# A two-layer decoder on 8 cores: each feed-forward in two passes over the tokens, and the sample's attention steps placed in the feed-forwards instead of in the prompt's attention

## What was changed

Each feed-forward is cut into two passes over tiles, (4, 0) and (1, 2, 3) in layer 0, (0, 1, 2) and (3, 4) in layer 1, so that each of its weights is loaded twice. Between the units of a pass (one tile of one weight block: 32 matmuls) stands a hook that does other work. The sample's keys, norm and queries go into pass 1 (the second of layer 0), with their weights in pieces of their own (`wS`). The slots, 146 as before, now stand at 43 units of pass 1, one in each of the 16 chunks of the prompt's keys and values, and at 47 units of pass 2, 40 of which hold two. None is left in the prompt's attention, its input projections or its memory attention. The sample's output projection stands at the end of pass 2. Passes 1 and 2 take five PSUM banks for the feed-forward instead of eight, the other two have eight. In pass 3 the outputs of tiles 0 to 2 are transposed and stored. TensorE's side of the diff, and the loads; VectorE and ScalarE have the same order:

```diff
-FT = ((4, 0, 1, 2, 3), (0, 1, 2, 4, 3))
+PASSES = ((0, (4, 0)), (0, (1, 2, 3)), (1, (0, 1, 2)), (1, (3, 4)))
+AT = ({4: 0, 0: 1}, {1: 1, 2: 2, 3: 3}, {0: 1, 1: 2, 2: 3}, {3: 1, 4: 0})
+NBLK = 11
+GUB = {}
+GUN = {}
+GUP = {}
+for p_ in range(4):
+    for blk_ in range(NBLK):
+        GUB[(p_, blk_)] = blk_ % (3 if p_ in (0, 3) else 2)
+for s_ in range(3):
+    of_ = [k_ for k_ in GUB if GUB[k_] == s_]
+    for n_, k_ in enumerate(of_):
+        GUN[k_] = n_ + 1
+        GUP[k_] = of_[n_ - 1] if n_ else None
+SLOTS = (range(0), range(9, 52), range(0, 47), range(0))
+TWICE = range(2, 42)
...
-    wgu = [sb("wgu%d" % i, [128, 8, 2, 256], BF16, a) for i in range(3)]
-    wdn = [sb("wdn%d" % i, [128, 4, D], BF16, a) for i in range(2)]
-    aT = [sb("aT%d" % i, [128, 4, n], BF16, a) for i, (_, n) in enumerate(TILES)]
+    wgu_a = [sb("wgu%d0" % i, [128, 8, 2, 256], BF16, a) for i in range(2)]
+    wdn_a = [sb("wdn%d0" % i, [128, 4, D], BF16, a) for i in range(2)]
+    aT = [sb("aT%d" % i, [128, 4, 512 if i else 128], BF16, a) for i in range(4)]
     sg = [sb("sg%d" % i, [128, 512], F32, a) for i in range(2)]
+    ktok_s = sb("ktok_s", [128, 512], F32, a)
+    kb16_s = sb("kb16_s", [128, 512], BF16, a)
+    ktmp_s = sb("ktmp_s", [128, 512], F32, [place["mvb0"]])
+    a = [R0]
+    wdn_b = [sb("wdn%d1" % i, [128, 4, D], BF16, a) for i in range(2)]
+    wgu_b = [sb("wgu%d1" % i, [128, 8, 2, 256], BF16, a) for i in range(2)]
+    wgu2 = sb("wgu2", [128, 8, 2, 256], BF16, [place["aT2"]])
+    WGU = (wgu_a + [wgu2], wgu_b + [wgu2])
+    WDN = (wdn_a, wdn_b)
...
+    wS = [sb("wS0", [128, 8, 512], BF16, [place["xn0"]]), sb("wS1", [128, 8, 512], BF16, [place["Vr1"]]),
+          sb("wS2", [128, 8, 512], BF16, [place["xn3"]])]
...
-                if l and i < 4 and c in (3, 5, 7):
-                    slot()
...
+        def ffn(p, hook):
+            l, tiles = PASSES[p]
+            banks = ALL if p in (1, 2) else WIDE
+            blk = u = 0
             for gi, (j0, nj) in enumerate(GROUPS):
                 for jb in range(nj // 2):
-                    s = blk % 3
-                    w.wait_ge(T.sem("wgu%d" % s), 32 * (((4, 4, 3)[s] if l else 0) + blk // 3 + 1))
-                    for k, i in enumerate(FT[l]):
+                    s = GUB[(p, blk)]
+                    for i in tiles:
+                        hook(u)
+                        u += 1
                         n = TILES[i][1]
-                        if blk == 0 and k + ahead < NT:
-                            norm(("ffn", l, FT[l][k + ahead]))
+                        w.wait_ge(T.sem("wgu%d" % s), 32 * GUN[(p, blk)])
                         for jj in range(2):
                             for half in range(2):
                                 key = ("gu", l, j0 + 2 * jb + jj, i, half)
-                                bk = B.take(WIDE, key)
+                                bk = B.take(banks, key)
                                 w.wait_ge(*B.empty(key))
                                 for kk in range(8):
                                     w.wait_ge(*T.at("xn", (("ffn", l, i), kk)))
-                                    mm = e.matmul(bk[:, 0:n], lhsT=wgu[s][:, kk, half, jj * 128:(jj + 1) * 128],
+                                    mm = e.matmul(bk[:, 0:n], lhsT=WGU[l][s][:, kk, half, jj * 128:(jj + 1) * 128],
                                                   rhs=xn[i][:, kk, :], start=kk == 0, stop=kk == 7)
                                 mm.then_inc(*B.full(key))
                     blk += 1
-                wd = wdn[gi % 2]
-                w.wait_ge(T.sem("wdn%d" % (gi % 2)), 16 * (l * 3 + gi // 2 + 1))
-                for k, i in enumerate(FT[l]):
+                wd = WDN[l][gi % 2]
+                for i in tiles:
+                    hook(u)
+                    u += 1
                     n = TILES[i][1]
-                    if gi == 5:
-                        hook(k)
+                    w.wait_ge(T.sem("wdn%d" % (gi % 2)), 16 * (p * 3 + gi // 2 + 1))
                     for c in range(8):
                         key = ("dn", l, gi, i, c)
-                        bk = B.take(WIDE, key)
+                        bk = B.take(banks, key)
                         w.wait_ge(*B.empty(key))
                         for jj in range(nj):
                             w.wait_ge(*B.drained(("gu", l, j0 + jj, i, 1)))
-                            mm = e.matmul(bk[:, 0:n], lhsT=wd[:, jj, c * 128:(c + 1) * 128], rhs=aT[i][:, jj, :],
+                            mm = e.matmul(bk[:, 0:n], lhsT=wd[:, jj, c * 128:(c + 1) * 128], rhs=aT[AT[p][i]][:, jj, :],
                                           start=jj == 0, stop=jj == nj - 1)
                         mm.then_inc(*B.full(key))
-            hook(NT)
+            hook(u)
...
+        def sample_chain(u):
+            if u == 1:
+                norm(("kv", 4))
+            elif u == 2:
+                project(4, 0)
+            elif u == 3:
+                norm(("mix", 1, 4))
+                keys(4, 0)
+            elif u in (5, 7):
+                sample_queries((u - 5) // 2)
+            if u in SLOTS[1]:
+                slot()
+
+        ffn(0, next_norms)
+        ffn(1, sample_chain)
...
             if t == 0:
                 norm(("kv", i))
-                slot()
             project(i, t)
-            if t:
-                slot()
-            keys(*KVCH[q - 1])
+            if q > 1:
+                keys(*KVCH[q - 1])
             slot()
...
                     mm.then_inc(*B.full(ka))
-                if k % 4 == 3:
-                    slot()
...
             if J == 3:
-                slot()
-                slot()
-                out_proj(1, 4)
                 norm(("ffn", 1, 0))
...
+        def sample_end(u):
+            if u < 2:
+                norm(("ffn", 1, u + 1))
+            if u in SLOTS[2]:
+                slot()
+            if u in TWICE:
+                slot()
+            if u in (48, 49):
+                out_proj(1, 4, range((u - 48) * 4, (u - 48) * 4 + 4))
+            elif u in (50, 51):
+                norm(("ffn", 1, u - 47))
+
+        def finish_rows(u):
+            if 2 <= u < 14:
+                outputs(OUTS[u - 2:u - 1])
+            elif u == 33:
+                outputs(OUTS[12:16])
+            elif u == 34:
+                outputs(OUTS[16:])
+
+        ffn(2, sample_end)
+        ffn(3, finish_rows)
...
         w = Eng(e)
@@ -1746,27 +1871,52 @@
                 e.dma_start(out=dst[:, half * 4:(half + 1) * 4, :],
                             in_=w_ap[half * 512:(half + 1) * 512, :].rearrange("(k p) n -> p k n", p=128)).then_inc(T.sem(name), 16)
 
-        def gu_weights(l, blk):
-            s = blk % 3
-            if blk >= 3:
-                w.wait_ge(*B.filled(("gu", l, 2 * blk - 5, FT[l][-1], 1)))
+        def gu_weights(p, blk):
+            l = PASSES[p][0]
+            s = GUB[(p, blk)]
+            before = GUP[(p, blk)]
+            if before is not None:
+                w.wait_ge(*B.filled(("gu", PASSES[before[0]][0], 2 * before[1] + 1, PASSES[before[0]][1][-1], 1)))
             for half in range(2):
                 c0 = half * DFF + blk * 256
-                e.dma_start(out=wgu[s][:, :, half, :],
+                e.dma_start(out=WGU[l][s][:, :, half, :],
                             in_=w_gu[l][:, c0:c0 + 256].rearrange("(k p) n -> p k n", p=128)).then_inc(T.sem("wgu%d" % s), 16)
 
-        def ffn_weights(l):
-            blk = 0
+        def dn_weights(p, gi):
+            l = PASSES[p][0]
+            j0, nj = GROUPS[gi]
+            if gi >= 2:
+                w.wait_ge(*B.filled(("dn", l, gi - 2, PASSES[p][1][-1], 7)))
+            elif p in (1, 3):
+                w.wait_ge(*B.filled(("dn", l, gi + 4, PASSES[p - 1][1][-1], 7)))
+            e.dma_start(out=WDN[l][gi % 2][:, 0:nj, :],
+                        in_=w_down[l][j0 * 128:(j0 + nj) * 128, :].rearrange("(j p) n -> p j n", p=128)).then_inc(T.sem("wdn%d" % (gi % 2)), 16)
+
+        def piece(k, src, c0):
+            e.dma_start(out=wS[k][:, :, :], in_=src[:, c0:c0 + 512].rearrange("(k p) n -> p k n", p=128)).then_inc(T.sem("ws%d" % k), 16)
+
+        def ffn_weights(p, hook):
+
+            deep = 3 if p in (0, 3) else 2
+            blk = u = 0
             for gi, (j0, nj) in enumerate(GROUPS):
-                if gi >= 2:
-                    w.wait_ge(*B.filled(("dn", l, gi - 2, FT[l][-1], 7)))
                 for jb in range(nj // 2):
-                    if blk >= 2:
-                        gu_weights(l, blk)
+                    for i in PASSES[p][1]:
+                        hook(u)
+                        u += 1
+                    if blk + deep < NBLK:
+                        gu_weights(p, blk + deep)
+                    elif p in (0, 2) and blk + 2 >= NBLK:
+                        gu_weights(p + 1, GUB[(p, blk)])
                     blk += 1
-                    if jb == 0:
-                        e.dma_start(out=wdn[gi % 2][:, 0:nj, :],
```

(163 more changed lines are left out.)

211 lines of the change are left out of this document (102 added, 109 removed).

## The computation

```python
def swiglu(x, w_gu, w_down):
    g, u = jnp.split(x @ w_gu, 2, axis=-1)        # w_gu (1024, 2 * 2816), w_down (2816, 1024)
    return (jax.nn.silu(g) * u) @ w_down
...
    for l in range(DEPTH):                        # DEPTH 2
        z = rmsnorm(h, g_mix[l]) @ w_in[l]
        z_tok, z_mem = z[..., :TOK_WIDTH], z[..., TOK_WIDTH:]
        if l < N_A:                               # layer 0: causal pooling
            tok, st = pool_mix(pool_prev[l], z_tok, w_pool[l], pool_scale[l])
        else:                                     # layer 1: forgetting attention, 8 heads of 64
            q = rmsnorm(z_tok.reshape(B, S, FOX_HEADS, FOX_HEAD_DIM), g_fox_q[l - N_A])
            tok = fox_attention(q, k_all, v_all, f_q, f_all, q_pos, k_pos).reshape(B, S, TOK_WIDTH)
        qm = rmsnorm(z_mem.reshape(B, S, MEM_HEADS, MEM_HEAD_DIM), g_mem_q[l])
        mo = mem_attention(qm, mem_k[l], mem_v[l]).reshape(B, S, MEM_WIDTH)
        h = h + jnp.concatenate([tok, mo], axis=-1) @ w_out[l]
        h = h + swiglu(rmsnorm(h, g_ffn[l]), w_gu[l], w_down[l])
        if l == N_A - 1:                          # shared keys, values and forget gates
            k_new, v_new, logf_new = shared_kv(h, g_kv, w_kv, g_fox_k, w_fg, b_fg)
```

## Baseline

| | before |
| --- | --- |
| median of 3 runs | 2509.62 us (2499.11 to 2510.42) |
| profiled execution, span of the slowest core | 2496.1 us |
| spans of the 8 cores | 2483.7 to 2496.1 us |
| PE busy | 2136.7 us (86%) |
| DVE busy | 984.2 us (39%) |
| ACT busy | 748.3 us (30%) |
| software DMA queue | 134.39 MB, 38.6% of 16 engines |
| mean granted TensorE clock, core 5 | 0.823 |

### Its profile

The page is one execution under the profiler, slowest core; times in us unless marked ns, Lnnn a source line. Parts: engine busy times, 40 slices in busy tenths (PEclk is TensorE's granted clock), DMA queues, the critical chain, the costliest instruction groups (busy, mean ns, idle before and its releaser), DMA issues.

```text
span 2496.1 us, 43264 instructions; the slowest of 8 cores (2483.7 to 2496.1 us)
## 1 busy us (share of the span) xinstructions
PE 2136.7 (86%) x15272; PEld 1121.6 (45%) x15272; DVE 984.2 (39%) x1970; ACT 748.3 (30%) x1527; POOL 403.3 (16%) x454
## 2 busy tenths in 40 slices
PE   3568889999999976666787978987998899999997
PEld 2323344444444433333353644553665444444444
DVE  2344445424433464444333242223222542443345
ACT  1244435111011032222444434444554511001101
POOL 0022220000000012221231322331332000000000
PEclk8688889999999977676758576568556999999998
DMA  9632324133211245545663644675866313223103
GB/s 208 143 51 43 43 35 60 19 50 51 31 21 26 35 69 96 99 86 90 103 98 45 100 70 69 98 102 65 116 100 92 51 18 51 35 24 45 26 1 144
DMA packets 130345, 168.90 MB, mean 68 GB/s; under 512 B 12140, under 2 KB 73708, under 8 KB 130139
## 3 DMA queue, kind: packets, MB, share of 16 engines
q0 software_dynamic: 115328, 134.39, 38.6%
q1 hardware_dynamic: 14811, 31.74, 3.6%
HBM read 278.90 MB, written 20.51 MB: 120 GB/s over the span
## 4 chain that ended last, share of the span: by engine, by line
PE 74%; ACT 8%; issue 7%; DVE 6%; DMA 3%; POOL 1%; DVEq 0%; ACTq 0%; SPq 0%; another core or an unknown queue 0%; POOLq 0%
PE bank L669 26%; PE bank L685 13%; PE bank L875 5%; PE bank L648 5%; PE bank L601 4%; PE bank L812 4%; PE bank L452 3%; PE bank L896 3%; PE bank L430 2%; PE bank L569 2%; ACT rstd L966 1%; DMA stg<-xp 1%; PE bank L879 1%; ACT sq L987 1%; ACT xn L977 1%
## 5 line engine op out<-in xcount | busy, mean ns | idle before, releaser
L669 PE MATMUL bank<-xn,wgu 128*128 128x512 bf16 (+1 forms) x3520 | 653.2, 347 | 2.8 <-DVE xn L1282 2.5
L669 PEld LDWEIGHTS bank<-xn,wgu 128*128 128x128 bf16 x3520 | 315.5, 98 | 337.3 <-issue 6.5
L1347 DVE TENSOR_TENSOR hT<-bank,hT 128x512 f32<-128x512 f32 (+1 forms) x560 | 326.6, 608 | 105.0 <-PE bank L648 46.7
L1067 ACT ACTIVATE sg<-bank 128x512 f32<-128x512 f32 (+1 forms) x220 | 117.1, 533 | 800.5 <-PE bank L669 797.4
L685 PE MATMUL bank<-aT,wdn 128*128 128x512 bf16 (+1 forms) x1760 | 331.2, 349 | 4.1 <-ACT stg L1269 3.2
L1436 DVE TENSOR_TENSOR aT<-bank,sg 128x512 bf16<-128x512 f32 (+1 forms) x220 | 133.9, 611 | 483.1 <-PE bank L669 481.9
L685 PEld LDWEIGHTS bank<-aT,wdn 128*128 128x128 bf16 x1760 | 157.6, 98 | 174.1 <-issue 12.5
L1800 POOL DMA_INDIRECT Vr<-cv,idx x128 | 122.2, 955 | 596.5 <-PE bank L572 334.6
L1241 ACT ACTIVATE PT<-bank,biasJ 128x512 bf16<-128x512 f32 (+1 forms) x320 | 188.0, 618 | 60.4 <-PE bank L896 19.9
L1378 DVE COPY KTg<-bank 128x1024 bf16<-128x1024 bf16 x144 | 99.1, 688 | 263.6 <-PE bank L601 256.8
L875 PE MATMUL bank<-qT,KTp 64*128 64x512 bf16 (+1 forms) x320 | 171.4, 539 | 0.0
(11 more groups left out here) (235 smaller groups left out, 2190.2 us busy)
## 6 DMA issues: line engine op xcount, KB each, us to landing
wgu<-w_gu POOLq DMA_DIRECT2D x44, 512.0 KB, 10.5
wdn<-w_down POOLq DMA_DIRECT2D x10, 1024.0 KB, 15.9
stg<-xp SPq DMA_DIRECT2D x16, 512.0 KB
y_p<-stg SPq DMA_DIRECT2D x16, 512.0 KB
wmkv<-w_mkv POOLq DMA_DIRECT2D x4, 1024.0 KB, 35.2
mks<-cmk POOLq DMA_DIRECT2D x16, 256.0 KB, 5.3
mvs<-cmv POOLq DMA_DIRECT2D x16, 256.0 KB, 4.1
vrp<-stg SPq DMA_DIRECT2D x16, 256.0 KB
```

What stands on the lines that cost most here:

```text
L669: mm = e.matmul(bk[:, 0:n], lhsT=wgu[s][:, kk, half, jj * 128:(jj + 1) * 128], rhs=xn[i][:, kk, :], start=kk == 0, stop=kk == 7)
L1347: e.tensor_tensor(out=hT[i][:, c, :], in0=B.t(key)[:, 0:n], in1=hT[i][:, c, :], op=ALU.add).then_inc(*B.drain(key))
```

## A guess before measuring

The prediction took TensorE to bound both feed-forwards at clock 1.00 and to be busy in the attention at 0.50. Costs of 308 us less 336 us given made -28 us: 2480 us, range 2400 to 2570.

## On the chip

Slower: a run takes 1.4% more time than it did.

| | before | changed |
| --- | --- | --- |
| time; in brackets the lowest and highest of four runs | 2504.36 us (2496.68 to 2510.42) | 2538.2 us, the mean of 2535.91 and 2540.51 us (2535.91 to 2662.84) |
| ratio | | 1.0135, 95% interval 1.0082 to 1.0187 |
| span of core 5 in the profile | 2496.1 us | 2539.0 us |
| PE, DVE, ACT busy | 2136.7, 984.2, 748.3 us | 2109.8, 982.2, 916.2 us |
| software DMA queue | 134.39 MB, 38.6% | 175.29 MB, 49.1% |

In two of the four runs of the changed kernel one die ran at a lower clock; they are left out of the ratio. The change makes the kernel 1.35% slower, although the mean clock is higher and TensorE is busy for 27 us less.

A forecast was written before the change was run, and what follows sets the result against it.

The forecast's parts named there:

- the price of the second step at the 40 doubled places of pass 2: Feed-forward, pass 2: a slot takes 1.1 us, and the second waits about 1.5 us for the first's scores, 60 us for 40.
- the strongest way to the other side: Pass 2: gaps of doubled slots and full queues lower the clock, dense matmuls pay double; about 2560 us, chance of slower 0.34.
- A slot costs 1.1 us in a feed-forward: Both feed-forwards: 130 slots taken in, at twice the attention's clock an estimated 1.1 us each, 143 us added.
- Taking the steps out of the attention gives 186 us: Prompt's attention: 80 slots between blocks give 146 us at clock 0.50; 34 in projections and memory attention about 40 us.
- The keys and values: Prompt's keys and values: the 16 slots that leave them give about 45 us.
- Hiding the sample's keys and queries gives 85 us: Sample's keys and queries: a chain of some 85 us goes behind the feed-forward's matmuls, where its work costs 30 us.
- 75 us of waits for weights and gathers: Passes 0, 2 and 3: DMA nearly full with steps and twice-loaded weights, so 75 us of waits added.
- The earlier outputs give 20 us: End of the kernel: earlier outputs shorten the tail by about 20 us.

## Looking back

### Why the prediction was wrong

The forecast was 28 us faster, 2480 us; the kernel became 1.35% slower, about 2538 us.

**The main cause is the price of the second step at the 40 doubled places of pass 2.** The forecast took 1.1 us for the slot and 1.5 us of waiting for the first slot's scores, 2.6 us in all or 104 us for 40. Measured, the 40 second slots cost 216.5 us on core 1, 5.4 us each: a place with two slots takes 13.57 us on average and the same place with one slot 8.22 us. With only these 40 slots put back into the attention the kernel took 2410.02 us, 3.6% faster than before; with the same slots left in pass 2 but moved to the middle of their units it took 2432.07 us, 2.7% faster. Nothing else was changed in either.

The step that failed is this wait: its size, and the clock that falls behind it. What the second slot costs in one place of the trace (13.6 us, against 8.08 us for a place with one slot) is:

- 2.74 us of waiting, where 1.5 us were forecast. VectorE's copy and bias, 0.69 and 0.28 us, and the exponential, 0.31 us, were to be expected; the 1.28 us load of ScalarE's table stands between them and was left out. The feed-forward's Silu and the step's exponential take turns on ScalarE, and at 28 of the 40 places (core 1) a load lies in the wait, which is 2.49 us on average. With the steps' exponentials computed as Silu, so that no load is needed, the wait in a like place was 1.47 us, about the forecast's 1.5 us, and the kernel took 2485.28 us. The Trainium skill ("ScalarE: Activation LUTs", What ACT_TABLE_LOAD costs) states about 1283 ns for the load and 1380 ns for a drain with it. The trace agrees with the 1283 ns; between these two places TensorE's wait differs by 1.27 us and not by the sum of both.
- 1.08 us for the slot itself, as forecast.
- About 1.5 us of a lower clock: the second slot takes 1.51 us instead of 1.08 us, and the unit behind it 8.12 us instead of 7.0 us. Its first matmuls run at clock 0.50, 1.2 GHz, after the gap. The prediction named the lower clock behind such gaps, with about 2560 us, as the strongest way to the other side, but gave it no term in the sum. The Trainium skill ("TensorE: Matmul & The Clock Gate", What's actually happening) says that the gate passes half of the pulses or all of them by how busy the engine has been recently; the rows agree, 1.00 before the gap and 0.50 behind it.

The other steps, on core 1:

- A slot costs 1.1 us in a feed-forward: right for a single slot, 1.08 us without a gap and at clock 1.00; by stages it was too small. Pass 1 grew by 52.7 us with its 43 slots, 1.2 us each, and feed-forward 1 by 65.0 us with its 47 first slots, 1.4 us each.
- Taking the steps out of the attention gives 186 us, at an unchanged clock of 0.50: the clock was right, the size too small. It gave 229.2 us; against the kernel with two passes and every step in its old place it is 225.7 us for 114 steps, 2.0 us each. The keys and values gave 67.0 us instead of 45.
- Hiding the sample's keys and queries gives 85 us, against 30 us for their work in the feed-forward: too large by some 57 us. Before the change there had been only 36 us from the start of the last down matmul to the prompt's first key projection (897.8 to 933.5 us on core 5). A stretch of 50 us at 31 us busy had been read as part of the chain, and nearly half of it was already the prompt's work. With two passes and every step in its old place, the start up to the prompt's first key projection took 933.0 us, against 930.6 us before: what was hidden came back as feed-forward time.
- 75 us of waits for weights and gathers: wrong. In pass 3 TensorE was busy for 120.00 of 120 us at a DMA share of 1.04, and in the profile of the changed kernel no wait in pass 2 is for a transfer. A single wait of 16.5 us on core 5, for the prompt's key and value weights, belongs here; with the steps in their old places it is not there:

```profile
PE bank L851 <- DMA wkv<-w_kv: 16.5, 1, 16.5
```

- With two passes and every step in its old place the kernel took 2484.54 us, 0.6% faster than before. The second load of the weights, 41 MB more on the software queue in the changed kernel, made TensorE wait for no weight block of a feed-forward in that kernel; whether it costs anything else was not measured apart from the sample's keys and the earlier outputs.
- The earlier outputs give 20 us: about 9 us, by feed-forward 1 to the end in that kernel (527.5 us against 536.4 us).

So the terms that missed on either side partly cancelled, apart from the second step. It alone is about 112 us dearer than forecast, nearly twice the 58 us by which the forecast missed, and without this excess the forecast's direction would have been right. What stays open is the rest of a place with the slot in mid-unit, 10.71 us on core 1 where two slot distances without a wait make 9.24 us: without table loads it was 10.15 us, at a DMA share of 0.98 and with waits both for VectorE and for transfers. These were not told apart.

### What to carry to other kernels

A pipelined side task put between dense units should, by these runs, advance by one stage per place: a second advance directly behind the first exposed the latency of its chain, though the other engines had room (ScalarE was busy for 95 of 400 us in pass 2). Price that gap from the chain on all engines, a change of ScalarE's table included, and add the dense matmuls that run at the lower clock behind it. Where the dense stage is full and the other stage runs at half the clock, a single step was cheaper in the dense stage (1.08 against 1.82 us in one place, 1.4 against 2.0 us by stages), and a doubled one dearer (5.4 against 2.2 us). Before counting a stretch as a chain to be hidden, read where its first and last instruction stand, and test the hiding by itself.

### What the runs showed of the hardware

- In the place shown, a wait of 2.74 us was followed by a second slot at a mean clock of 0.62 and dense matmuls at 0.50; from 1816.5 us on, some 4 us after the gap, the clock was 1.00 again. Behind a wait of 1.47 us, in the kernel without table loads, it was 1.00 throughout, but other places of that kernel fell (0.92 from 1850 to 2100 us). In pass 1, with single slots of 1.08 us of small matmuls, it was 1.00.
- The attention's matmuls (64 rows by 512 columns, and 65 columns) ran at clock 0.50 while TensorE was busy for 50.00 of 50 us. Neither taking the steps out nor leaving them in changed that, so a busy share of 1 in the profile does not by itself mean full clock.
- With table loads, mid-unit slots had ScalarE busy for 116.85 of 250 us, without them for 34.34 us, and the mean place became only 0.56 us shorter. With the two slots back to back it became 1.36 us shorter. At these rates it is not busy time but the place of the load in the chain that costs.
